# Squares, own columns and a third head's keys moved around the row sums, and value weights loaded in four parts: a hybrid decoder block on eight cores

## What was changed

On ScalarE the squares of tiles 0 and 1 move from the end of the list to behind tiles 2 and 3. The own columns are scaled there, in eight instructions, and no more on GpSimd in one. VectorE adds the squares up in their order, and makes the low part of the third head's (head 2's) key weights ahead of the own sums, the lambda sums ahead of the scaled keys, and the queries one by one. On TensorE the whole first half of head 2's keys and the first queries are laid around the sums and roots, and queries 1 and half of the second half's keys between the first and the second scores. The row sums use another bank. The value weights come in four parts, each issued when the pooling input whose weights lay there is done, between the output weights, and each pair of value products waits for its part. Row scaling and splitting stay on GpSimd.

```diff
-        SX_BANK, SO_BANK, RS_BANK, Q_BANK, S_BANK, T_BANK = 4, 5, 7, 6, 0, 6
+        SX_BANK, SO_BANK, RS_BANK, Q_BANK, S_BANK, T_BANK = 7, 5, 7, 6, 0, 6
...
-        SQ_ORDER = (2, 3, 4, 5, 6, 7, 0, 1)
...
+            load_wk23(2)
             sp.dma_start(xo[:, :, :], x_own).then_inc(xo_here, 16)
-            load_wk23(2)
...
+            def load_wv(i):
+                ks = slice(2 * i, 2 * i + 2)
+                sp.wait_ge(u_mm, i + 1)
+                sp.dma_start(wv[:, ks, :], w_v[:, ks, :]).then_inc(wv_here[i], 16)
+
+            load_wo(0)
             for i in range(4):
-                sp.dma_start(wo_raw[:, WO_PARTS[i], :], w_out[:, WO_PARTS[i], :]).then_inc(wo_here[i], 16)
-            sp.wait_ge(u_mm, G)
-            sp.dma_start(wv[:, :, :], w_v).then_inc(wv_here, 16)
+                load_wv(i)
+                if i % 2:
+                    load_wo(i // 2 + 1)
+            load_wo(3)
... GpSimd
-            gp.wait_ge(xo_here, 16)
-            gp.wait_ge(g1_here, 16)
-            nc.gpsimd.tensor_tensor(hTo[:, :, :], xo[:, :, :], g1c[:, :].rearrange("p (k o) -> p k o", o=1).to_broadcast([P, KD, OWN]),
-                                    ALU.mult).then_inc(hto_ready, 1)
... ScalarE
             high_xt(2)
+            square_xt(0)
             high_wk01(1)
             high_xt(3)
+            square_xt(1)
             square_xt(2)
...
             square_xt(7)
-            square_xt(0)
-            square_xt(1)
+            high_wk23(2)
             act.wait_ge(xo_here, 16)
             nc.scalar.activation(xo_sq[:, :, :], xo[:, :, :], ACT.Square).then_inc(sq_o, 1)
-            high_wk23(2)
+            for k in range(KD):
+                nc.scalar.activation(hTo[:, k, :], xo[:, k, :], ACT.Copy, scale=g1c[:, k:k + 1]).then_inc(hto_ready, 1)
... VectorE
-            add_squares(2, 3)  ...  add_squares(0, 2)
+            add_squares(1)     ...  add_squares(7)      # one after each low part, 6 and 7 behind the last
+            low_wk23(2)
...
-            low_wk23(2)
...
-            scaled_kt(0, 0)
-            scaled_kt(1, 0)
-            scaled_q(0, 1)
-            scaled_kt(0, 1)
-            scaled_kt(1, 1)
             (lambda sums)
+            scaled_kt(0, 0)
+            scaled_kt(1, 0)
+            scaled_q(0, 0)
+            scaled_kt(0, 1)
+            scaled_kt(1, 1)
...
             scaled_kt(2, 0)
+            scaled_q(1, 1)
             mask_max(1)
... TensorE
             row_sums()
-            queries(0)
+            keys(2, 0, 0, 2)
             own_sums()
             spread_roots(0)
-            queries(1)
+            queries(0)
+            keys(2, 0, 2, 5)
             spread_own()
             spread_roots(1)
-            keys(2, 0, 0, 4)
+            keys(2, 0, 5)
             scores(0)
-            keys(2, 0, 4)
+            queries(1)
+            keys(2, 1, 0, 4)
+            pe.wait_ge(qt_ready, 2)
             scores(1)
-            pe.wait_ge(qt_ready, 2)
             queries(2)
             queries(3)
-            keys(2, 1, 0, 4)
+            keys(2, 1, 4)
             transpose_att(0)
-            keys(2, 1, 4)
...
             def values(d):
                 z_copied(d)
+                pe.wait_ge(wv_here[d // 2], 16)
...
-                    pe.wait_ge(wv_here, 16)
```

More of the change, by code:

```diff
@@ L175, in k_done @@
             return 2 * h + half + 1
-        SQ_ORDER = (2, 3, 4, 5, 6, 7, 0, 1)
-        def squared(k):
-            return SQ_ORDER.index(k) + 1
         WO_PARTS = (slice(4, 6), slice(0, 2), slice(2, 4), slice(6, 8))
@@ L203, in hybrid_block @@
         wk_here = [sem(f"wk_here{i}") for i in range(6)]
-        wv_here, x2_here, g2_here, gf_here = sem("wv_here"), sem("x2_here"), sem("g2_here"), sem("gf_here")
+        wv_here = [sem(f"wv_here{i}") for i in range(4)]
+        x2_here, g2_here, gf_here = sem("x2_here"), sem("g2_here"), sem("gf_here")
         wo_here = [sem(f"wo_here{i}") for i in range(4)]
@@ L295, in _, with load_wo @@
                 load_x(t)
+            def load_wo(i):
+                sp.dma_start(wo_raw[:, WO_PARTS[i], :], w_out[:, WO_PARTS[i], :]).then_inc(wo_here[i], 16)
+            def load_wv(i):
[3 more added lines that the diff above has]
+            load_wo(0)
             for i in range(4):
-                sp.dma_start(wo_raw[:, WO_PARTS[i], :], w_out[:, WO_PARTS[i], :]).then_inc(wo_here[i], 16)
-            sp.wait_ge(u_mm, G)
-            sp.dma_start(wv[:, :, :], w_v).then_inc(wv_here, 16)
+                load_wv(i)
+                if i % 2:
+                    load_wo(i // 2 + 1)
+            load_wo(3)
             def load_gu(c):
@@ L626, in low_xt @@
                 if k >= 2:
-                    ve.wait_ge(sq_x, squared(k))
+                    ve.wait_ge(sq_x, k + 1)
                 nc.vector.scalar_tensor_tensor(out=xT_lo[k][:, cols], in0=xT_raw[:, k, cols], scalar=g1c[:, k:k + 1],
@@ L630, in low_xt, with add_squares @@
                                                op1=ALU.subtract).then_inc(xt_lo, 1)
[L632 to L639, removed]
+            def add_squares(k):
+                ve.wait_ge(sq_x, k + 1)
+                if k > 1:
+                    ve.wait_ge(sum_x, k - 1)
+                nc.vector.tensor_tensor(sq[0][:, :], sq[0][:, :], sq[k][:, :], ALU.add).then_inc(sum_x, 1)
             def scaled_kt(h, half):
@@ L713, in _ @@
             low_xt(3)
+            add_squares(1)
             low_xt(4)
+            add_squares(2)
             low_wk01(2)
             low_xt(5)
-            add_squares(2, 3)
+            add_squares(3)
             low_xt(6)
             low_wk01(3)
-            add_squares(2, 4)
+            add_squares(4)
             low_xt(7)
-            add_squares(2, 5)
+            add_squares(5)
             low_xt(8)
-            add_squares(2, 6)
-            add_squares(0, 7)
-            add_squares(0, 1)
-            add_squares(0, 2)
+            add_squares(6)
+            add_squares(7)
+            low_wk23(2)
             ve.wait_ge(sq_o, 1)
@@ L985, in queries @@
                 pe.wait_ge(wq_here[h], 16)
-                pe.wait_ge(hto_ready, 1)
+                pe.wait_ge(hto_ready, KD)
                 for k in range(KD):
```

## What the kernel has to compute

```python
h = rms_norm(x, norm1_g)
proj = h @ w_in                      # q | k | v | u, 512 columns each
a = softmax(q1 k1^T) v - lam * softmax(q2 k2^T) v      # causal, per head
a = rms_norm(a, subln_g) * (1 - lam0)
p = causal_multiscale_pool(u, pool_w, pool_scale)      # windows 2, 4, 8, 16
x = x + concat(a, p) @ w_out
h2 = rms_norm(x, norm2_g)
x = x + (silu(h2 @ w_gate) * (h2 @ w_up)) @ w_down
return rms_norm(x, final_g)
```

## Baseline

| | |
|---|---|
| three runs | 255.37, 264.91, 275.13 us; median 264.91 us |
| profiled execution | 255.38 us |
| its slowest core (core 2) | span 253.6 us; the cores lie between 244.0 and 253.6 us |
| busy share of the span, core 2 | TensorE 92%, VectorE 68%, ScalarE 53%, GpSimd 17% |
| DMA | 59.31 MB, mean 234 GB/s |

### One profiled run, no edit

One profiled execution on the slowest core, in us unless ns is written; L12 is line 12 of the kernel. 1 busy time (PEld: TensorE's weight loads), 2 busy tenths in 40 slices (PEclk: granted clock), 3 DMA queues, 4 the chain that ended last, 5 costly groups with the idle time before them and its releaser, 6 DMA issues.

```text
span 253.6 us, 3017 instructions; the slowest of 8 cores (244.0 to 253.6 us)
## 1 busy us (share of the span) xinstructions
PE 232.9 (92%) x1172; PEld 193.7 (76%) x1172; DVE 172.3 (68%) x201; ACT 134.6 (53%) x151; POOL 43.4 (17%) x33
## 2 busy tenths in 40 slices
PE   7979849999999999759999999899999999999990
PEld 7758639858868789649999877688888888887870
DVE  1439994679945563603473498999988868879923
ACT  2479900337544393240413447995758766777613
POOL 2000403848999200000000101000000000000002
PEclk9999995999999999967999999999999999999997
DMA  4999999602300699992400999999999999999002
GB/s 93 216 389 342 274 317 329 239 18 38 131 3 0 202 284 306 359 348 83 160 0 5 304 372 319 332 323 346 339 351 340 337 345 348 349 340 386 5 0 83
DMA packets 11822, 59.31 MB, mean 234 GB/s; under 512 B 1824, under 2 KB 1952, under 8 KB 6944
## 3 DMA queue, kind: packets, MB, share of 16 engines
q1 hardware_dynamic: 11808, 59.13, 69.7%
HBM read 58.60 MB, written 0.52 MB: 233 GB/s over the span
## 4 chain that ended last, share of the span: by engine, by line
PE 61%; DMA 18%; ACT 8%; DVE 7%; issue 3%; SPq 1%; POOLq 0%; POOL 0%; DVEq 0%; ACTq 0%
PE PS L910 11%; PE PS L912 11%; PE PS L911 11%; PE PS L916 9%; DMA dn_raw<-w_dn 7%; DMA wv<-w_v 6%; DMA xT_raw<-x_cols 4%; PE PS L988 4%; PE PS L1107 3%; PE PS L1009 3%; ACT xT_hi L414 3%; DVE sq L636 2%; ACT sq L417 2%; DVE gu_low L792 2%; PE PS L1034 2%
## 5 line engine op out<-in xcount | busy, mean ns | idle before, releaser
L792 DVE TENSOR_TENSOR gu_low<-gu_raw,gu_high 128x2048 fp32r<-128x2048 f32 x22 | 49.9, 2284 | 3.5 <-ACT gu_high L522 3.5
L522 ACT CAST gu_high<-gu_raw 128x2048 fp32r<-128x2048 f32 x22 | 41.9, 1914 | 16.6 <-DMA gu_raw<-w_gu 12.6
L910 PE MATMUL PS<-gu_high,h2T_hi 128*128 128x512 f32 x80 | 31.3, 391 | 1.1 <-DVE gu_low L792 1.1
L912 PE MATMUL PS<-gu_high,h2T_lo 128*128 128x512 f32 x80 | 31.2, 390 | 0.0
L911 PE MATMUL PS<-gu_low,h2T_hi 128*128 128x512 f32 x80 | 31.1, 389 | 0.0
L859 DVE TENSOR_TENSOR dn_low<-dn_raw,dn_high 128x2048 fp32r<-128x2048 f32 x11 | 25.2, 2289 | 5.0 <-ACT dn_high L541 4.9
L541 ACT CAST dn_high<-dn_raw 128x2048 fp32r<-128x2048 f32 x11 | 21.1, 1914 | 8.6 <-DMA dn_raw<-w_dn 8.6
L804 DVE TENSOR_SCALAR zT<-PS,g1c 128x512 f32<-128x512 f32 x4 | 3.0, 751 | 23.7 <-PE PS L1100 23.7
L910 PEld LDWEIGHTS PS<-gu_high,h2T_hi 128*128 128x128 f32 x80 | 15.0, 188 | 4.7 <-issue 1.3
L389 POOL TENSOR_SCALAR ms<-ss 128x1 f32<-128x1 f32 x2 | 0.5, 241 | 103.2 <-ACT h2n L597 93.1
L628 DVE SCALAR_TENSOR_TENSOR xT_lo<-xT_raw,g1c,xT_hi 128x1024 fp32r<-128x1024 f32 (+1 forms) x9 | 13.0, 1441 | 7.6 <-ACT sq L417 4.4
(11 more groups left out here) (167 smaller groups left out, 506.9 us busy)
## 6 DMA issues: line engine op xcount, KB each, us to landing
gu_raw<-w_gu SPq DMA_DIRECT2D x22, 1024.0 KB, 19.2
dn_raw<-w_dn SPq DMA_DIRECT2D x11, 1024.0 KB, 16.6
xn<-x_all SPq DMA_DIRECT2D x8, 512.0 KB, 17.4
wo_raw<-w_out SPq DMA_DIRECT2D x4, 1024.0 KB, 14.6
xT_raw<-x_cols SPq DMA_DIRECT2D x7, 512.0 KB, 12.4
wq<-w_q SPq DMA_DIRECT2D x4, 512.0 KB, 18.9
wu<-w_u SPq DMA_DIRECT2D x4, 512.0 KB, 4.9
wv<-w_v SPq DMA_DIRECT2D x1, 2048.0 KB, 15.6
```

Of the source, the lines that this page charges most:

```text
L522: nc.scalar.copy(gu_high[c % 2][:, ks, :], gu_raw[c % GU_SLOTS][:, ks, :]).then_inc(gu_hi, 1)
L792: nc.vector.tensor_tensor(gu_low[c % GU_SLOTS][:, ks, :], gu_raw[c % GU_SLOTS][:, ks, :], gu_high[c % 2][:, ks, :].bitcast(F32), ALU.subtr ...
L910: nc.tensor.matmul(dst, a_hi, b_hi, start=start, stop=False)
L912: return nc.tensor.matmul(dst, a_lo, b_hi, start=False, stop=stop)
```

## Timing with the edit

The kernel now needs 3.4% less time.

The changed kernel's median is 255.51 us (246.48 to 263.72, four runs), beside 260.25 us (255.37 to 275.13, four runs) for the kernel before. Two of each four are slow runs, the changed kernel's profiled one among them (its cores 0, 1, 6 and 7 were granted only 0.87 to 0.88 of full speed over the whole span): the medians mix them in, the ratio of comparable runs leaves them out. That ratio is 0.966 with an interval of 0.960 to 0.972: 3.4% faster. The forecast was 253 us for the median, and that 255.51 lies near it says little, for the reason just given. On the scale of the profiled execution it was 248.5; the comparable runs of the changed kernel stand at 246.3 to 247.6. Cores 2 to 5 are read in the first profile, and a second profile of the same kernel (label e11_changed_again) where all eight cores matter.

The account below looks back on a forecast made before the run. TensorE's two waits on core 2, each with half clock behind, were the bound: 253.6 - 2.8 - 7.8 = 243.0. Core 7 ends last: 252.6 - 2.8 - 3.1 = 246.7, plus 1.8 is 248.5 profiled; median 253, range 244 to 262 us.

Parts of the forecast that it names:

- The forecast case: Whole kernel: shorter waits in front and no value-weight wait give 248.5 us profiled, 6.9 us gained; chance 0.60.
- Sums of squares: Phase one: sums ready at 34.3 us instead of 37.9, TensorE's wait ahead of row sums 0.6 us, not 3.5.
- Waits in the new order: TensorE in front: about 1.6 us ahead of the first root spread, 0.3 us ahead of the second scores.
- Third scores: Core 2, third head's scores: start at 67.4 us against 70.23, gain 2.8 us, bounds 1.6 to 5.0.
- the page's rule: VectorE against GpSimd: the later instruction waits for the whole other; third scores then at 69 us or later.
- rival 1: Front: GpSimd's row work blocks VectorE and takes the front gain; total gain 4 to 5 us; chance 0.17.
- Full clock in front: TensorE around row sums and queries: no clock drop behind the shorter waits, 3.4 us regained.
- rival 2: Front: TensorE's clock drops all the same, 1.7 to 3.4 us lost; total gain 4 to 5 us; chance 0.12.
- Value weights: Ahead of value products: core 2 gains 4.8 us of wait and 3.0 of slow clock, core 7 3.1 us.
- Which core is last: Core 7 becomes slowest at 246.7 us, core 2 reaches 243.0; the program gains 6.9 us, not 10.6.
- The last stage as a block of fixed length: From the last z product on: length unchanged, 113.2 us on core 2 and 116.2 on core 7.

Follow-up runs that it names:

- e11_changed_again: The changed kernel itself, run and profiled again with no further edit: ratio 0.964 to the kernel before.
- old order: The changed kernel with TensorE's list of before between the row sums and the first transposes: one comparable run only, 248.77 us, no ratio.
- fill in front: The kernel before with 12 unused identity products on TensorE between the first keys and the row sums: ratio 0.994 to the kernel before.
- Parts alone: The kernel before with only the value weights loaded in four parts between the output weights: ratio 0.983 to the kernel before.
- one load: The changed kernel with the value weights in one load behind all output weights again: ratio 0.983 to the kernel before.
- fill at both: The kernel before with 12 unused identity products ahead of the row sums and 16 ahead of the value-weight wait: ratio 0.989 to the kernel before.
- both waits: The changed kernel with one key step moved ahead of the first root spread and GpSimd's splits started after the second combination: ratio 0.957 to the kernel before.
- own columns on GpSimd: The changed kernel with the own columns scaled by one GpSimd instruction again, not eight ScalarE pieces: ratio 0.973 to the kernel before.

## Afterwards

### Why the prediction came out as it did

The forecast case came true, and its two causes are shown: each half of the change alone gives 1.7%. Inside the front, the own columns and TensorE's order were undone one by one; the move of the squares and the other moves on VectorE were not. Not every step held, and that the sum came out 1 to 2 us from the measured time is in part luck: two steps missed, one way each.

**Sums of squares: right.** Row sums start at 34.1 on core 3 and at 33.7 to 34.7 on the eight cores of the second profile, forecast 34.3; the wait ahead of them is 0 to 0.3 us. The eight pieces cost 0.36 us each, taken at 0.32 within 0.2 to 0.45, and are covered by ScalarE's wait for the root. With them back on GpSimd the last stage starts 1.9 us later.

**Waits in the new order: right.** 1.0 us for the root where 1.6 was forecast (GpSimd starts it at 37.3, forecast 37.5, and needs 1.44 us, not 1.94), 0.2 ahead of the second scores, forecast 0.3. The old order shows what the new one avoids: 2.0 us there.

**Third scores: within the bounds, 2.0 us ahead of the value taken.** Core 3 reaches them at 65.4 and waits 0.5 us for VectorE; seven of eight cores of the second profile do so at 65.1 to 66.5. The forecast took 67.4: the second masks' end at 58.1, and from there to the scaled third keys 9.3 us, as before the change. The masks end at 57.3, and the rest takes 8.0 us (to 65.3). The prediction parted the 9.3 us into 6.2 of work and 3.1 of blocking by GpSimd; the rows of core 2 before give 5.6 and 3.7. A subtraction cost 2.2 of the 3.7 (2.39 us at 63.49 for what takes 0.22), and scalings of rows the other 1.5: the two pairs took 2.10 and 2.25 us, and take 1.42 where GpSimd is idle. The second pair stands in the earlier trace rows, the first is this one:

```profile
60.89 2.10 DVE L696 SCALAR_TENSOR_TENSOR prob<-prob,cc 128x512 f32<-128x512 f32 x2
```

After the change one subtraction still blocks VectorE, under the first combination instead of under the second, and costs 3.56 - 1.42 = 2.1 us; the scaling behind it costs 0.3 (0.49 us for the tiny operation of 0.22). 5.6 + 2.4 are the 8.0 us. The Trainium skill, page "SBUF — State Buffer", section "Who interferes with whom", has the later one wait for the whole of the other. The subtraction agrees: started at 58.01, 0.3 us behind the pair, it takes 2.76 us instead of the 2.38 of the earlier trace rows, as if it waited for the pair's first half, and the pair's second half ends at 61.31, 0.54 us behind the subtraction's end at 60.77. The scaling does not: the second pair, at 62.34, lies wholly under it and takes 1.42 us all the same. The time worked out for the page's rule, third scores at 69 or later, did not come, because only one meeting costs a whole instruction; rival 1 needed two. Moving that one away, with splits later on GpSimd, is worth 1.5 us at the start of the last stage and about half a per cent of the time.

**Full clock in front: right on four cores of eight.** In the second profile the clock from 38 to 50 us is 1.00 on cores 1, 3, 4 and 5, but 0.88, 0.92 and 0.92 on cores 0, 6 and 7, and 0.77 on core 2. On core 2 TensorE has no wait over 0.3 us between 18.4 us and the drop, which sets in at about 36.7: row sums run at full speed (1.95 us), the sixth matmul of the third head's keys takes 0.58 us where the four ahead of it take 0.39, and then own sums (0.69 us, 0.42 on core 4), root spread (1.11, 0.65) and queries are slow. Core 2, three rows, and then core 4, two:

```profile
36.75 0.58 PE L913 MATMUL PS<-xT_hi,wk_low 128*128 128x512 f32 x1
...
38.00:50.00 12.00, 11.91 (x53) 9.45 (x54) 4.51 (x12) 2.54 (x5) 7.85 (x4) 0.77 0.80 276
38.87 3.62 PE L989 MATMUL PS<-hTo,wq 128*128 128x128 f32 x16
...
38.00:50.00 12.00, 11.43 (x70) 9.08 (x71) 6.27 (x14) 3.35 (x6) 7.62 (x5) 1.00 0.72 260
38.96 1.95 PE L989 MATMUL PS<-hTo,wq 128*128 128x128 f32 x16
```

So a part of rival 2 came true. From row sums to second scores core 2 needs 21.15 us (54.86 - 33.71) and core 4 18.91 (52.72 - 33.81): 2.2 us lost, and this is the core that enters the last stage last. It made core 2's third scores come at 67.3, which is the forecast's 67.4 by luck: for another reason than the one given. That the one-column row sums bring the drop about is a guess from where it stands. The fill in front doesn't settle it: it still has 0.86 on core 2, but there a wait of 0.8 us was left ahead of the row sums, and core 1 has 1.00 behind one of 1.2. What decides it stays open.

**Value weights: right, to 0.2 us.** From third scores to the last stage core 2 gains 67.1 - 59.2 = 7.9 us (forecast 7.8) and core 7 3.3 (forecast 3.1). Parts alone, one load and fill at both show the wait, its removal and its clock one by one.

**Which core is last: wrong in its working.** I applied core 2's gain in front, 2.8 us, to core 7, and read only core 7's value wait. The front of core 7 before the change was slower than core 2's:

```profile
37.66 3.58 PE L973 MATMUL PS<-ones,sq 128*128 128x1 f32 x16 [3.76 <-DVE sq L636]
...
70.90 1.99 PE L1009 MATMUL PS<-kT,qT 64*128 64x512 f32 x8
```

Its row sums were at half speed and its clock from 38 to 50 us was 0.63, a loss of 4.4 us. So it won 5.3 us there, not 2.8. "Nothing slow follows it" was true of its value wait, but its slow stretch was elsewhere. In the second profile cores 2 and 7 have the same span, 245.5 us, where core 7 alone was to be last with 246.7.

**The last stage as a block of fixed length: the step that failed.** It was to keep its length, 113.2 us on core 2 and 116.1 on core 7. It became 115.7 and 117.6, and 1.7 us longer as a mean. The two errors stand against each other: core 7 gained 2.5 us more in front, and 1.5 us of it went here; its last store came at 242.4 us where the forecast had 243.7. Core 2, forecast at 239.9, ended at 242.2.

What the experiments show of the stage: 1.5 MB more make it 5.1 us longer; half a megabyte less ahead of the last weights goes with 1.5 us shorter, as means of one profile each, and with the fastest time. TensorE's work is its floor. No core of any run has a stage under 112.5 us, and on the cores at 112.5 TensorE waits 1.1 us in it; its loads set only what comes on top, and before the change five cores of eight were within 0.8 us of the floor.

Why the same loads cost more after the change is argued only. Before, the cores entered the stage from 128.2 to 137.3 us, now from 124.3 to 126.5, so all eight load at once; and in the first 28 us of the stage a core took 314 GB/s as a mean of the eight before, and 301 in the second profile, with the DMA engines as busy (0.94 and 0.95). The lower rate goes with the longer stage in other runs too (one load 309 GB/s and 113.3 us, both waits 302 and 115.0, fill in front 298 and 115.7). The spread of the starts doesn't go with it everywhere: of the runs with the same loads the fill in front has the longest stage, with starts 5.5 us apart, own columns on GpSimd has 114.5 with starts 1.7 apart, and the spread alone was never changed. It stays open.

### What to carry to other kernels

Cost each wait of TensorE twice, by its length and by the granted clock of the microseconds behind it, and do so on every core that may end last, in each stage: the second slowest core can have its loss in another place. Where a last stage is longer than TensorE's work in it because of its loads, look for what in its queue is not needed there; half a megabyte moved behind the last weights gave as much as the moved splits. And a busy wait is no cure: it gave back the clock of the front, 2.8 us, and 0.6% of the time.

### What the runs showed of the hardware

- TensorE's granted clock fell to half with no wait over 0.3 us in the 18 us ahead of it: core 2 of the second profile, 0.50 from 39 to 42 us behind row sums that ran at full speed (1.95 us). Other cores with the same instructions, 1, 3, 4 and 5, kept 1.00.
- GpSimd's subtraction and VectorE's two-input operation delay each other both ways: 2.38 became 2.76 us on GpSimd and 1.42 became 3.56 on VectorE. Under GpSimd's scaling the same VectorE pair took 1.42 us when it began 1.6 us behind the scaling (core 3 after), and 2.10 and 2.25 when it began 0.2 and 0.1 us behind one (core 2 before).
- ScalarE scaled eight tiles of 128x192 elements in 2.86 us, 0.36 each in a row (one lasts 0.44, and they overlap).
- A core takes 340 GB/s with all eight cores loading (160 to 200 us, DMA share 1.00), and 1.5 MB more cost 5.1 us. In the first 28 us of the last stage it took 314 GB/s with starts 9.1 us apart, and 301 with starts 2.2 apart.
